# End of two expert stages: another PSUM bank for the last output, turned activations copied first, idle products before the last scatter, a signal per block

### What is the reference?

```python
def hierarchical_moe(h, w_grp, b_grp, w_exp, b_exp, w1, w3, w2):
    """Top-1 expert group, then top-2 SwiGLU experts inside it."""
    ...
    out = jnp.zeros_like(t)
    for e in range(N_EXPERTS):
        hid = jax.nn.silu(t @ w1[e]) * (t @ w3[e])
        out = out + gate[:, e:e + 1] * (hid @ w2[e])
    return out.reshape(B, S, D)
...
    x = x + hierarchical_moe(rms_norm(x, norm_ffn_g[i]), ...)
```

### What does the change do?

The last expert's `y` goes into bank 4 in place of bank 5, and its second product no longer waits for `ylo` of expert 14. VectorE does `take_turns(15)` before `low_y(14)`. TensorE issues eight idle products (128x256 bf16, into bank 6, read by nobody) ahead of the last scatter. The scatter signals after each block of 128 tokens, block 0 on a new semaphore `first_block`, and the first residual add waits for that one alone. All of it holds for both layers.

```diff
--- before.py
+++ after.py
...
@@ -398,6 +398,9 @@
             return 16 * (loads_before(L, s_) + units_in(L, s_) + e // 3 + 1)
 
         BANKS = (4, 6, 7, 0, 1, 2, 3, 5)
+
+        def y_bank(e):
+            return bank(5 if e < NE - 1 else 4)
 
         def read_count(L, u):
 
@@ -913,9 +916,9 @@
                     j = e % 2
                     act.wait_ge(gate_ready, L * NE + e + 1)
                     act.wait_ge(y_done, L * NE + e + 1)
-                    own.inc(s.activation(yhi[0:64, j, :], bank(5)[0:64, :], ACT.Copy, scale=slot_gate[j][0:64, :]),
+                    own.inc(s.activation(yhi[0:64, j, :], y_bank(e)[0:64, :], ACT.Copy, scale=slot_gate[j][0:64, :]),
                             ysb_ready)
-                    own.inc(s.activation(yhi[64:P, 1 - j, :], bank(5)[64:P, :], ACT.Copy, scale=slot_gate[j][64:P, :]),
+                    own.inc(s.activation(yhi[64:P, 1 - j, :], y_bank(e)[64:P, :], ACT.Copy, scale=slot_gate[j][64:P, :]),
                             ysb_ready)
 
                 for e in range(NE):
@@ -1326,7 +1329,7 @@
                     for at_, i in ((0, j), (64, 1 - j)):
                         rows = slice(at_, at_ + 64)
                         dve.wait_ge(ysb_ready, 2 * (L * NE + e) + at_ // 64 + 1)
-                        own.inc(v.scalar_tensor_tensor(out=ylo[rows, i, :], in0=bank(5)[rows, :],
+                        own.inc(v.scalar_tensor_tensor(out=ylo[rows, i, :], in0=y_bank(e)[rows, :],
                                                        scalar=slot_gate[j][rows, :],
                                                        in1=yhi[rows, i, :].bitcast(F32), op0=ALU.mult,
                                                        op1=ALU.subtract), ylo_ready)
@@ -1338,13 +1341,17 @@
                     dve.wait_ge(sil_ready, L * NE + e + 1)
                     own.inc(v.tensor_tensor(hid, sil, bank(4 + 2 * (e % 2))[:, S:2 * S], ALU.mult), hid_ready)
                     further(e)
-                    if e >= 1:
+                    if 1 <= e < NE - 1:
                         low_y(e - 1)
                 take_turns(NE - 1)
+                low_y(NE - 2)
                 low_y(NE - 1)
 
-                dve.wait_ge(scatter_done, (NE // 2) * (L + 1))
                 for b_ in range(TB):
+                    if b_ == 0:
+                        dve.wait_ge(first_block, (NE // 2) * (L + 1))
+                    else:
+                        dve.wait_ge(scatter_done, (NE // 2) * (L + 1))
                     own.inc(v.tensor_tensor(x[:, b_, :].rearrange("p (c n) -> p c n", c=2),
                                             x[:, b_, :].rearrange("p (c n) -> p c n", c=2),
                                             ps[:, 2 * b_:2 * b_ + 2, :], ALU.add), x_new)
@@ -1748,7 +1755,7 @@
                             for y_ in (yhi, ylo):
                                 ins = t.matmul(bank(2 * b + o), pturn[:, o, b * P:(b + 1) * P], y_[:, o, :],
                                                start=False, stop=False, skip_group_check=True)
-                    ins.then_inc(scatter_done, 1)
+                        ins.then_inc(scatter_done if b else first_block, 1)
 
                 zb = zeros.bitcast(mybir.dt.bfloat16)
 
@@ -1776,10 +1783,10 @@
                 def second_expert(e):
 
                     pe.wait_ge(hturn_ready, L * NE + e + 1)
-                    if e >= 1:
+                    if 1 <= e < NE - 1:
                         pe.wait_ge(ylo_ready, 2 * (L * NE + e))
                     wait_w2(e)
-                    second(e, hturn, bank(5), e % 2, y_done)
+                    second(e, hturn, y_bank(e), e % 2, y_done)
 
                 def more(e):
 
@@ -1835,6 +1842,7 @@
                         second_expert(e - 1)
                 turn_expert(NE - 1)
                 second_expert(NE - 1)
+                keep_clock(8, 6)
                 scatter_pair(NE // 2 - 1)
 
             norm_T(N_MIX0)
```

More of the change, by code:

```diff
@@ L326, in build @@
             more_turned more_turns_read more_out more_out_read more_done more_step base_ready hi_split lo_split
-            dense_ready gathered hd_act hd_dve hd_pad gate_ready ylo_ready tail_zero u_ready shifted_in taps_done""".split()
+            dense_ready gathered hd_act hd_dve hd_pad gate_ready first_block ylo_ready tail_zero u_ready shifted_in taps_done""".split()
         (x_in, mem_in, small_in, mixc_in, early_in, t5_stored, t5_in, fgain_in, out_done, piece_hi, piece_lo,
@@ L339, in build @@
          more_done, more_step, base_ready, hi_split, lo_split, dense_ready, gathered, hd_act, hd_dve,
-         hd_pad, gate_ready, ylo_ready, tail_zero, u_ready, shifted_in, taps_done) = (sem(n) for n in names)
+         hd_pad, gate_ready, first_block, ylo_ready, tail_zero, u_ready, shifted_in, taps_done) = (sem(n) for n in names)
         MORE_STEPS = 2
```

### What does the profiler show before the change?

One profiled execution on the slowest core, in us unless ns is written; L12 is line 12 of the kernel. 1 busy time (PEld: TensorE's weight loads), 2 busy tenths in 40 slices (PEclk: granted clock), 3 DMA queues, 4 the chain that ended last, 5 costly groups with the idle time before them and its releaser, 6 DMA issues.

```text
span 1091.9 us, 15870 instructions
## 1 busy us (share of the span) xinstructions
PE 988.2 (91%) x6306; PEld 687.9 (63%) x6306; DVE 346.0 (32%) x719; ACT 343.5 (31%) x598; POOL 305.6 (28%) x293
## 2 busy tenths in 40 slices
PE   5999997998989999988799998899889997998994
PEld 4987964787755555544399775479756554455452
DVE  3251434123273333322410133421355332133134
ACT  5645312455521111111355433454541110011012
POOL 3865622662500000000187500275521000000000
PEclk9999999899989999999999999999998999999898
DMA  9992622342448999999986423243084999799740
GB/s 339 394 253 78 231 78 95 136 155 77 182 204 365 424 428 423 426 423 423 395 300 200 172 77 128 104 154 131 30 326 169 425 424 425 309 426 425 296 187 39
DMA packets 54677, 280.45 MB, mean 257 GB/s; under 512 B 2472, under 2 KB 3504, under 8 KB 38064
## 3 DMA queue, kind: packets, MB, share of 16 engines
q1 hardware_dynamic: 53088, 276.55, 64.7%
q10 hardware_dynamic: 1488, 2.48, 0.6%
HBM read 275.62 MB, written 1.06 MB: 253 GB/s over the span
## 4 chain that ended last, share of the span: by engine, by line
PE 73%; DMA 13%; DVE 6%; ACT 4%; issue 2%; SPq 1%; POOL 0%; DVEq 0%; ACTq 0%
PE ps L1453 22%; PE ps L1714 17%; DMA ring<-in_moe_w 11%; PE ps L1740 9%; PE ps L1469 5%; PE ps L1474 4%; PE ps L1749 2%; PE ps L1659 1%; PE ps L1501 1%; PE ps L1519 1%; PE ps L1646 1%; PE ps L1425 1%; PE ps L1698 1%; SPq L521 1%; PE ps L1703 1%
## 5 line engine op out<-in xcount | busy, mean ns | idle before, releaser
L652 POOL TENSOR_TENSOR arena_r<-ring,arena_r 128x512 fp32r<-128x512 f32 x112 | 145.4, 1307 | 200.8 <-ACT arena_r L702 194.7
L1714 PE MATMUL ps<-ring,arena 128*64 128x256 f32 x1536 | 178.9, 387 | 15.6 <-DMA ring<-in_moe_w 15.6
L1714 PEld LDWEIGHTS ps<-ring,arena 128*64 128x64 f32 x1536 | 110.6, 139 | 83.7 <-issue 34.1
L615 POOL COPY arena<-arena 128x256 f32 x64 | 23.9, 400 | 422.5 <-PE ps L1714 308.4
L652 POOL TENSOR_TENSOR vmem_r<-ring,kmem_r 128x512 fp32r<-128x512 f32 x80 | 106.4, 1344 | 79.6 <-ACT kmem_r L702 75.2
L1740 PE MATMUL ps<-ring,xs 128*64 128x512 f32 x384 | 89.4, 608 | 8.2 <-DVE xs L1315 4.5
L1329 DVE SCALAR_TENSOR_TENSOR hT_r<-ps,st,hT_r 64x512 fp32r<-64x512 f32 x64 | 48.0, 750 | 136.6 <-ACT hT_r L916 135.6
L702 ACT ACTIVATE arena_r<-ring 128x512 fp32r<-128x512 f32 x112 | 68.7, 630 | 67.0 <-PE ps L1453 66.9
L923 ACT ACTIVATE xs<-ps 128x256 f32<-128x256 f32 x32 | 12.3, 383 | 222.9 <-PE ps L1714 222.8
L1453 PE MATMUL ps<-arena_r,hT_r 128*128 128x512 f32 x256 | 71.7, 400 | 2.2 <-issue 2.2
L702 ACT ACTIVATE kmem_r<-ring 128x512 fp32r<-128x512 f32 x80 | 49.3, 629 | 57.2 <-PE ps L1453 57.0
(11 more groups left out here) (298 smaller groups left out, 1468.2 us busy)
## 6 DMA issues: line engine op xcount, KB each, us to landing
ring<-in_moe_w SPq DMA_DIRECT2D x66, 2048.0 KB, 18.3
spare<-in_moe_w SPq DMA_DIRECT2D x10, 2048.0 KB, 16.5
arena<-in_moe_w SPq DMA_DIRECT2D x10, 2048.0 KB, 21.0
extra<-in_moe_w SPq DMA_DIRECT2D x10, 2048.0 KB, 21.9
ring<-in_xa_wkv SPq DMA_DIRECT2D x8, 2048.0 KB, 11.4
ring<-in_even_w_in SPq DMA_DIRECT2D x6, 2048.0 KB, 20.6
ring<-in_odd_w_qkv SPq DMA_DIRECT2D x6, 2048.0 KB, 23.7
ring<-in_xa_wq SPq DMA_DIRECT2D x4, 2048.0 KB, 9.0
```

The costliest lines, as they stand in the source:

```text
L615: g_.tensor_copy(hsel[:, k, (e % 2) * CAP:(e % 2 + 1) * CAP], hd[:, k, bass.ds(at, CAP)]).then_inc(hsel_ready, 1)
L652: g_.tensor_tensor(lo, ring[:, slot(L, u), k * 512:(k + 1) * 512], hi.bitcast(F32), ALU.subtract).then_inc(piece_lo, 1)
L1714: ins = t.matmul(bank(to)[64 * c:64 * c + 64, r * S:(r + 1) * S], tokens[:, k, :], w[:, k, c, :], start=(k == 0), stop=(k == KD - 1))
```

### How long did it take before?

| what | value |
|---|---|
| time, median of 3 | 1095.29 us (1094.08 to 1095.31) |
| the profiled execution | 1093.68 us, span 1091.9 us |
| PE busy | 988.2 us, 91% of the span |
| DVE busy | 346.0 us, 32% |
| ACT busy | 343.5 us, 31% |
| chain that ended last | PE 73%, DMA 13%, DVE 6%, ACT 4%, issue 2% |
| mean granted TensorE clock | 0.973 |

### Did it help?

The edit saved 0.56% of the run time.

The changed kernel took 1087.54 us (median of 17, 1084.51 to 1092.78), the kernel before 1094.08 us in the same comparison (median of 17, 1089.48 to 1096.9). The ratio is 0.9944, 95% interval 0.993 to 0.9959: faster by 6.1 us (4.5 to 7.7). The span of the profiled execution fell from 1091.9 to 1085.2 us; PE's busy time stayed (988.2 and 989.0 us, now with the new idle products, 1.90 us in each layer, in it): what went is time in which TensorE waited.

The account below looks back on a forecast made before the run. Each expert stage's end was taken as bound by latency, pieces waiting in turn on TensorE, ScalarE and VectorE. Layer 0's 1.75 + 1.05 = 2.8 us and layer 1's 1.75 + 1.05 + 1.5 = 4.3 us made 7.1 us: 1088.3 us, within 1086.6 to 1091.0.

Parts of the forecast that it names:

- layer 0's share: End of layer 0's expert stage: 1.75 us plus 1.05 us, together 2.8 us, should reach the program's end.
- The last second product starts earlier: End of each expert stage: with another bank and the copy first, it starts at about 1070.3, not 1072.07, saving 1.75 us.
- A signal for each block: At each layer's last scatter: one residual add runs under the scatter's second half, gaining 1.05 us per layer.
- The idle products keep the clock in layer 1: Layer 1's last scatter: idle products in the 2.4 us wait keep the clock; scatter falls to 2.1 us, gaining 1.5 us.
- a way to no gain at all: Layer 0's 2.8 us lost to weights, last scatter slow, half clock elsewhere costs 3 us: 1095.3 us; 0.05 for within 0.2%.

### Why was the prediction right in its time and wrong in layer 0?

The main cause of the gain is layer 1's end. From the end of the last turn to the end of the second residual add it took 14.31 us before and 10.17 us in the changed kernel, 4.14 us less. With the change made in layer 1 alone the stretch took 10.16 us, and the time fell by 4.5 us (ratio 0.9959, interval 0.9937 to 0.9982); the whole change gave 6.1 us (4.5 to 7.7). Of the 4.14 us, 1.75 us are the earlier start of the last product, and 2.40 us the scatter at full clock together with an add that runs beside the scatter's second half.

The forecast was 1088.3 us within 1086.6 to 1091.0, by a sum of 7.1 us; measured were 1087.54 us and 6.1 us less than the kernel before, whose median over 17 runs lay 1.2 us below the one over three that the forecast started from. That the forecast time came out within 0.8 us is in part luck: the sum was 1.0 us too large and the start 1.2 us too high, and in the profiles layer 0's share didn't last through layer 1.

- **The last second product starts earlier, 1.75 us for each layer.** Forecast from VectorE's order: it finished expert 14's remainder before it copied the activations that TensorE waited for. Right in layer 1: 2.27 us from turn to product before, 0.52 after. In layer 0 it was 1.5 us: the product then waited for expert 15's own weights, and the profile names their DMA as the releaser, 0.74 us after the turn. With another bank and the new order alone, the kernel was 4.3 us faster (ratio 0.9961, 0.9942 to 0.9981).
- **A signal for each block, 1.05 us for each layer.** Right in kind, slightly too large: from the scatter's start to the second add's end it took 4.51 us before and 3.59 us after in layer 0, 0.92 us less, since four of the eight products take 1.21 us and not half of 2.11.
- **The idle products keep the clock in layer 1, 1.5 us.** Right in size: the scatter took 3.59 us at a lower clock before and 2.11 us at full clock after. Added alone to the kernel before, they took 1.49 us off the stretch. But they are not the only thing that prevents the fall. With the new order and bank alone the scatter took 2.11 us as well, and with everything but the idle products 2.58 us. With layer 1 left as before the fall met the last second product in one profile (5.35 us in place of 3.65) and not the scatter (2.12 us). So within the rest of the change only 0.26 us of the stretch hung on them, in the one profile without them. The Trainium skill, page "TensorE: Matmul & The Clock Gate", section "What's actually happening", says that the clock follows how busy the array has been recently. These traces agree as far as that: every clock fall at these ends stands behind a wait of 2.3 to 2.8 us, but waits of that length passed without one too.
- **Layer 0's share, 2.8 us, was the step that missed.** The forecast had it reach the end, since the next layer's weights are released by TensorE's own progress. Only 0.86 us of it (18.79 - 17.93) was left when layer 1's first projection product started; 0.86 to 0.93 us in the three kernels that had the full change there. The sum of 1.52 us for the earlier product and 0.92 us for the signal was cut by two costs that the forecast's sum left out, both in the norm behind the expert stage. A third took what was left, later in layer 1. The forecast had named a stretch of lower clock elsewhere only as a way to no gain at all.
- **First cost, 1.0 us: VectorE and GpSimd.** The norm's square of block 1 on VectorE took 2.28 us in place of 1.26. GpSimd was subtracting weight pieces until 536.77, and the square began at 535.58 and ended 1.1 us after GpSimd. With two of the four pieces put behind the square it took 1.23 us again, so the subtraction was the cause. Moving them gained nothing: they then held up the operations behind it (1.10 us in place of 0.17). The adds ahead of it, with one operand in PSUM (the banks that TensorE writes), kept their 1.2 us each beside the same GpSimd work. The Trainium skill, page "SBUF — State Buffer", section "Who interferes with whom", states that VectorE instructions with two SBUF inputs contend with a GpSimd instruction that reads SBUF, and calls the port pair that they share an exclusive lock. The traces agree: the square has two SBUF inputs (the same block of `x` twice) and ended 1.1 us after GpSimd, about its own length of 1.23 us.
- **Second cost, 0.6 us: the clock fell later.** With the full change in layer 0, the norm's transposes took 3.36 to 3.48 us in three of three kernels; with the idle products left out 2.05 us, and without any change there 2.05 or 2.06 us. The transposes lost 1.4 us, of which 0.57 us showed in the start of the projection (3.24 us after the transposes' start in place of 2.67), as a wait of 0.61 us behind them vanished. Without the idle products the fall was not gone but met the scatter instead (3.15 us), and layer 0's stretch was 17.36 us, 0.5 us better than with them. Idle products alone, in the old order, did not bring the fall (2.05 us). In these profiles it came only with the earlier order and the idle products together; why it lands there is not settled.
- **Third cost, what was left: the clock fell once more.** About 205 us after layer 0's last turn, at the norm ahead of layer 1's cross-attention, the transposes took 3.23 us at a granted clock of 0.61 in place of 2.06 us at 1.00. Until there 0.85 us had been kept; at layer 1's last turn it was gone (542.24 us from turn to turn, 542.07 before). The same transposes took 3.23 to 3.55 us in the four kernels whose layer 0 had the new order, bank and signal, and 2.05 or 2.06 us in the four others, behind the same wait of 1.94 to 1.96 us. Why the clock fell there is open.

The accounts close within a stage: in layer 0, 1.52 + 0.92 - 1.02 - 0.57 = 0.85 us against 0.86 measured; in layer 1, 1.75 us for the product and 2.40 us (5.98 - 3.58) for clock and signal together, 4.15 against 4.14. They don't close for the whole. From layer 0's last turn to the end of the span the changed kernel's profile is 4.0 us shorter (560.2 us in place of 564.2), which is layer 1's gain alone; the other 2.7 us of the 6.7 us between the two spans lie ahead of that turn, in work that the change doesn't touch. The timed 6.1 us has an interval that reaches down to 4.5, and the step from about 4.1 to 6.1 us is open. With layer 0 alone changed the time was 2.0 us lower, with an interval that reaches zero, so the runs don't settle what layer 0's end is worth on the average. A candidate for the rest is how often the clock falls elsewhere: 6 of the 17 runs of the kernel before took 1089.5 to 1090.7 us and 11 took 1093.8 to 1096.9, so its median lies in the upper group. One profile of each kernel can't say how often.

### What carries over to other kernels?

Where an engine's queue holds a short operation that others wait for behind a longer one that nobody needs yet, swap them, if the buffer conflict can be removed too. Here, at the end of a stage with nothing behind it to hide the wait, the product started 1.75 us earlier, about the 1.53 us that the longer operation took; in layer 0 only 1.5 us, as the weights then came last. Before a saving in the middle of a program is booked in full, read the next few microseconds behind it: what else is running then on GpSimd, what the weights' arrival allows, and where TensorE's next wait falls. Then follow the saving to the end of the program: 0.85 us survived for 205 us here and was lost in one stretch of lower clock. Idle products against a falling clock should be tried at each place by itself: in single profiles they took 1.5 us off layer 1's end in the old order and 0.26 us in the new one, and in layer 0 the next projection started 0.5 us later with them.

### What did the runs show of the hardware?

A wait of about the same length on TensorE doesn't bring the lower clock every time. Ahead of a scatter, 2.4 us of idleness was followed by 2.11 (twice), 2.12, 2.14, 2.58, 3.15, 3.45 and 3.59 us for the same eight products. Ahead of the 16 transposes at the norm before layer 1's cross-attention, 1.94 to 1.96 us was followed by 2.05 or 2.06 us four times and by 3.23 to 3.55 us four times. The kernel before, unchanged, took from 1086.6 us (mean granted clock 0.978) to 1099.5 us (0.963) in 35 runs.

An operation of VectorE on two elements (128x2) took 1.10 us in place of 0.17 while GpSimd subtracted 128x512 tiles (in the kernel with two weight pieces put behind the norm's square). It ended at 538.83 us and the subtraction that was running at 538.81: here the hold-up was what was left of GpSimd's instruction, five times the length of the operation itself.
